# Two RMS norms' sums and factor spreading as f32r products of exact ones, with the token sums picked on VectorE and the second norm's consumers placed later

**Trace summary.** The page is one execution under the profiler, slowest core; times in us unless marked ns, Lnnn a source line. Parts: engine busy times, 40 slices in busy tenths (PEclk is TensorE's granted clock), DMA queues, the critical chain, the costliest instruction groups (busy, mean ns, idle before and its releaser), DMA issues.

```text
span 374.0 us, 6367 instructions; the slowest of 8 cores (372.3 to 374.0 us)
## 1 busy us (share of the span) xinstructions
PE 365.0 (98%) x2501; PEld 338.4 (90%) x2501; DVE 267.6 (72%) x412; ACT 215.5 (58%) x349; POOL 42.4 (11%) x68
## 2 busy tenths in 40 slices
PE   7999999999999999999999999999999999999994
PEld 6787788898999999999999999999999998888883
DVE  3685569588777786655799999988888887445322
ACT  3772795888355536545486668666566655434313
POOL 1002104200233350011332000000000000000001
PEclk9999999999999999999999999999999999999999
DMA  7999533355656425656554466875555545565302
GB/s 168 304 281 267 201 115 112 112 170 173 167 159 234 167 64 188 194 183 223 167 174 134 157 195 199 209 209 198 168 178 191 195 170 169 184 209 166 115 2 112
DMA packets 19470, 65.29 MB, mean 175 GB/s; under 512 B 2288, under 2 KB 3696, under 8 KB 19312
## 3 DMA queue, kind: packets, MB, share of 16 engines
q1 hardware_dynamic: 19008, 64.34, 54.6%
q10 hardware_dynamic: 432, 0.53, 0.4%
HBM read 63.82 MB, written 1.05 MB: 173 GB/s over the span
## 4 chain that ended last, share of the span: by engine, by line
PE 88%; DMA 7%; DVE 2%; issue 1%; ACT 1%; SPq 0%; POOLq 0%; POOL 0%; DVEq 0%
PE ps L811 84%; DMA w_raw<-weights 7%; PE ps L859 1%; DVE w_lo L479 1%; ACT w_hi L322 1%; PE ps L860 1%; PE ps L1018 0%; PE ps L841 0%; DVE diag L488 0%; PE ps L874 0%; PE ps L872 0%; DVE scratch L585 0%; DVE w_lo L609 0%; ACT w_hi L369 0%; POOLq L71 0%
## 5 line engine op out<-in xcount | busy, mean ns | idle before, releaser
L479 DVE TENSOR_TENSOR w_lo<-w_raw,w_hi 128x1024 fp32r<-128x1024 f32 x112 | 138.7, 1242 | 70.4 <-ACT w_hi L322 70.0
L322 ACT ACTIVATE w_hi<-w_raw 128x1024 fp32r<-128x1024 f32 x112 | 117.8, 1055 | 95.7 <-PE ps L811 83.4
L811 PE MATMUL ps<-operand_a,w_hi 128*128 128x258 f32 x768 | 138.4, 282 | 0.0
L811 PEld LDWEIGHTS ps<-operand_a,w_hi 128*128 128x128 f32 x768 | 119.0, 189 | 0.0
L811 PE MATMUL ps<-operand_a,w_lo 128*128 128x258 f32 x384 | 108.8, 283 | 0.0
L811 PE MATMUL ps<-operand_b,w_hi 128*128 128x258 f32 x448 | 82.2, 284 | 0.0
L811 PEld LDWEIGHTS ps<-operand_a,w_lo 128*128 128x128 f32 x384 | 72.5, 189 | 0.0
L811 PEld LDWEIGHTS ps<-operand_b,w_hi 128*128 128x128 f32 x448 | 69.3, 189 | 0.3
L811 PE MATMUL ps<-operand_b,w_lo 128*128 128x258 f32 x224 | 63.1, 282 | 0.0
L811 PE MATMUL ps<-w_hi,operand_c 128*128 128x512 f32 x176 | 55.7, 395 | 0.0
L811 PE MATMUL ps<-w_hi,operand_a 128*128 128x512 f32 x168 | 53.3, 396 | 0.8 <-DVE w_lo L479 0.8
(11 more groups left out here) (103 smaller groups left out, 304.3 us busy)
## 6 DMA issues: line engine op xcount, KB each, us to landing
w_raw<-weights SPq DMA_DIRECT2D x112, 512.0 KB, 3.6
x<-x_t SPq DMA_DIRECT2D x8, 192.0 KB, 8.3
w_raw<-weights SPq DMA_DIRECT2D x4, 256.0 KB, 6.3
row<-v_bias SPq DMA_DIRECT2D x1, 1024.0 KB, 12.0
b_s<-gate_bias SPq DMA_DIRECT2D x1, 516.0 KB, 13.4
row<-out_gain SPq DMA_DIRECT2D x1, 512.0 KB, 5.9
out<-scratch ACTq DMA_DIRECT2D x2, 256.0 KB, 2.5
ws<-gate_w SPq DMA_DIRECT2D x1, 256.0 KB, 12.4
```

Of the source, the lines that this page charges most:

```text
L322: nc.scalar.activation(w_hi[:, p % SPLIT, :], w_raw[:, p % RAW, :], ACT.Copy).then_inc(w_hi_ready, 1)
L479: nc.vector.tensor_tensor(w_lo[:, p % SPLIT, :], w_raw[:, p % RAW, :], w_hi[:, p % SPLIT, :].bitcast(f32), ALU.subtract).then_inc(w_ready, 1)
L811: mm = nc.tensor.matmul(out_ap, left[l], right[r], start=first and n == 0, stop=last and n == 2)
```

**Starting point.**

| | before |
|---|---|
| time, median of 3 runs | 376.25 us (375.53 to 392.36) |
| the profiled execution | 375.68 us, span 374.0 us on the slowest core |
| granted TensorE clock | 0.996 to 0.999 of full speed on all cores |
| TensorE busy | 365.0 us (98%) |
| VectorE, ScalarE, GpSimd busy | 267.6 (72%), 215.5 (58%), 42.4 us (11%) |
| TensorE's share of the chain that ended last | 88%, 84% of the span in L811 (`product`) |
| VectorE's split of a panel (L479) | 1242 ns each, 112 times |
| ScalarE's split of a panel (L322) | 1055 ns each, 112 times |

**Task.**

```python
def rms_norm(x, g):
    xf = x.astype(jnp.float32)
    y = xf * lax.rsqrt(jnp.mean(xf * xf, axis=-1, keepdims=True) + EPS)
    return (y * g.astype(jnp.float32)).astype(x.dtype)

def mixer_gmlp(h, w_in, b_in, v_norm_g, w_s, b_s, w_out):
    z = jax.nn.gelu(h @ w_in + b_in)
    u, v = jnp.split(z, 2, axis=-1)
    v = rms_norm(v, v_norm_g)
    ...
    v = jnp.einsum('gts,bcsgd->bctgd', ws, v) + b_s.T[:, :, None]
    return (u * v) @ w_out

def conv_ffn(h, w_up, conv_w, conv_b, w_down):
    z = causal_dwconv(h @ w_up, conv_w) + conv_b
    g, v = jnp.split(z, 2, axis=-1)
    return (jax.nn.silu(g) * v) @ w_down

x = x + mixer_gmlp(rms_norm(x, a_norm_g[0]), ...)
x = x + conv_ffn(rms_norm(x, ffn_norm_g[0]), ...)
return rms_norm(x, final_norm_g)
```

**Change tried.** For each of the two norms, the squares (already added up over the eight feature tiles) are split into a high and a low part, and two products with a 128x128 matrix of ones put every token's sum on all partitions. VectorE picks each token's sum from them by a product with the identity and a reduction. The factors' diagonal is split in the same way and spread by two f32r products. The first spreading stands after panel 9 instead of panel 6, the second after the fourth Z panel instead of the second; `Z_LAG` is 4 instead of 2, and the steps of `h` move. The high and low parts use the end of `operand_c`. Left out below: the new semaphores, and a cast in one memset.

```diff
     HALF_COLS = COLS // 2
-    Z_LAG = 2
+    SPREAD_AFTER = 9
+    Z_SPREAD_AFTER = 3
+    Z_LAG = 4
     WARM_UPS, WARM_COLS = 17, HALF_COLS
...
         normed = sb("normed", [P, 2, WIDE])
+        picked = normed[:, :, :].rearrange("p i n -> p (i n)")[:, 0:CH * P].rearrange("p (c n) -> p c n", c=CH)
+        ss_token = sb("ss_token", [P, CH])
         squares = sb("squares", [P, COLS])
...
         ident = sb("ident", [P, P])
-        ones = sb("ones", [P, P])
-        diag = sb("diag", [P, WIDE])
+        ones = sb("ones", [P, P], f32r)
+        sq = operand_c[:, :, FT * TOKENS:FT * TOKENS + CH * P]
+        diag = operand_c[:, :, FT * TOKENS:FT * TOKENS + WIDE]
         r_wide = sb("r_wide", [P, 2, WIDE])
...
-        SUM_BANKS, NORM_BANKS = (6, O_BANKS[6]), (7, O_BANKS[7])
+        SUM_BANKS, NORM_BANKS = (6, O_BANKS[6]), (V_BANKS[1][2], O_BANKS[7])
...
         V_LO = {8: (0, 1), 9: (2, 3), 10: (4, 5), 12: (6, 7), 13: (8,)}
-        H_STEPS = {8: (0,), 9: (1,), 10: (2, 3), 11: (4,), 12: (5,), 13: (6,), 14: (7,)}
-        WS_PARTS = ((OWN, P, 0), (0, P, HALO), (0, P, HALO + P))
+        H_STEPS = {10: (0,), 11: (1, 2), 12: (3,), 13: (4, 5), 14: (6,), 15: (7,)}
+        H2_STEPS = {0: (0, 1), 1: (2,), 2: (3,), 3: (4,), 4: (5,), 5: (6,), 6: (7,)}
+        X_PARTS = ((OWN, P, 0), (0, P, HALO), (0, P, HALO + P))
+        X_WINDOWS = (0, P, 2 * P)
...
+            def squares_hi(squares_of):
+                nc.scalar.activation(sq[:, 0, 0:squares_of.shape[-1]], squares_of, ACT.Copy).then_inc(sq_hi_ready, 1)
+            def diag_hi(r, parts):
+                for c, (t0, t1, col) in enumerate(parts):
+                    nc.scalar.activation(diag[:, 0, col:col + t1 - t0], ident[:, t0:t1], ACT.Copy,
+                                         scale=r[:, c:c + 1]).then_inc(diag_hi_ready, 1)
             act.dma_start(par[:, 0:2 * KT], scales).then_inc(gains_loaded, 16)
...
+                if p == Z0:
+                    act.wait_ge(x2_summed, KT - 1)
+                    squares_hi(x2_sq[:, 0, :])
+                if p == Z0 + 2:
+                    act.wait_ge(root_ready, 3)
+                    diag_hi(r_x2, X2_PARTS)
                 for n in DRAIN_BEFORE.get(p, ()):
                     v_drain(*divmod(n, CH))
+                if p == SPREAD_AFTER - 1:
+                    act.wait_ge(ident_made, 2)
+                    act.wait_ge(sums_done, 1)
+                    act.wait_ge(root_ready, 1)
+                    diag_hi(r_x, X_PARTS)
                 if p == U0 + 1:
...
                     v_drain(*divmod(n, CH))
+                if p == SUM_AFTER - 1:
+                    act.wait_ge(x_summed, Q)
+                    squares_hi(x_sq[:, 0, :])
...
-                if 0 <= j + 1 < KT:
-                    if j + 1 == 0:
-                        act.wait_ge(w_used, Z0)
-                    h_hi(h_ffn, j + 1, g_ffn, KT + j + 1)
+                for k in H2_STEPS.get(j, ()):
+                    h_hi(h_ffn, k, g_ffn, KT + k)
...
-            def spread(r, parts):
+            def squares_lo(squares_of, which):
+                cols = squares_of.shape[-1]
+                dve.wait_ge(sq_hi_ready, which + 1)
+                nc.vector.tensor_tensor(sq[:, 1, 0:cols], squares_of, sq[:, 0, 0:cols].bitcast(f32),
+                                        ALU.subtract).then_inc(sq_ready, 1)
+            def pick(windows, which):
+                dve.wait_ge(sums_done, which + 1)
+                for c, t in enumerate(windows):
+                    nc.vector.tensor_tensor(picked[:, c, :], ps[:, SUM_BANKS[which], t:t + P], ident[:, :],
+                                            ALU.mult).then_inc(norm_picked, 1)
+                dve.wait_ge(norm_picked, (CH + 1) * which + CH)
+                nc.vector.tensor_reduce(ss_token[:, :], picked, mybir.AxisListType.X, ALU.add).then_inc(norm_picked, 1)
+                dve.wait_ge(norm_picked, (CH + 1) * (which + 1))
+            def diag_lo(r, parts, which):
                 for c, (t0, t1, col) in enumerate(parts):
-                    nc.vector.tensor_scalar(diag[:, col:col + t1 - t0], ident[:, t0:t1], r[:, c:c + 1], None,
-                                            ALU.mult).then_inc(diag_ready, 1)
+                    dve.wait_ge(diag_hi_ready, CH * which + c + 1)
+                    nc.vector.scalar_tensor_tensor(out=diag[:, 1, col:col + t1 - t0], in0=ident[:, t0:t1],
+                                                   scalar=r[:, c:c + 1], in1=diag[:, 0, col:col + t1 - t0].bitcast(f32),
+                                                   op0=ALU.mult, op1=ALU.subtract).then_inc(diag_ready, 1)
...
                 if p == Z0:
-                    dve.wait_ge(sums_done, 2)
-                    mean_of(mean_x2[:, :], ps[:, SUM_BANKS[1], 0:CH], D)
-                    dve.wait_ge(root_ready, 3)
-                    spread(r_x2, X2_PARTS)
+                    squares_lo(x2_sq[:, 0, :], 1)
                 if p == Z0 + 1:
+                    pick(X2_WINDOWS, 1)
+                    mean_of(mean_x2[:, :], ss_token[:, :], D)
+                if p == Z0 + 3:
+                    diag_lo(r_x2, X2_PARTS, 1)
+                if p == Z0 + Z_LAG:
                     dve.wait_ge(norm_spread, 2)
...
                     x_lo(p + SPLIT)
-                if p == SUM_AFTER:
-                    dve.wait_ge(sums_done, 1)
-                    mean_of(mean_x[:, :], ps[:, SUM_BANKS[0], 0:CH], D)
                 if p == SUM_AFTER + 1:
                     dve.wait_ge(ident_made, 2)
+                    pick(X_WINDOWS, 0)
+                    mean_of(mean_x[:, :], ss_token[:, :], D)
+                if p == SUM_AFTER + 2:
                     dve.wait_ge(root_ready, 1)
-                    spread(r_x, WS_PARTS)
                     dve.wait_ge(b_v_loaded, 16)
-                if p == SUM_AFTER + 2:
+                if p == SPREAD_AFTER:
+                    diag_lo(r_x, X_PARTS, 0)
+                if p == SPREAD_AFTER + 1:
                     dve.wait_ge(norm_spread, 1)
...
                     nc.vector.tensor_tensor(x_sq[:, 0, :], x_sq[:, 0, :], x_sq[:, 1, :], ALU.add).then_inc(x_summed, 1)
+                if p == SUM_AFTER - 1:
+                    squares_lo(x_sq[:, 0, :], 0)
                 for n in V_LO.get(p, ()):
...
-                if 0 <= j + 1 < KT:
-                    h_lo(h_ffn, j + 1, g_ffn, KT + j + 1)
+                for k in H2_STEPS.get(j, ()):
+                    h_lo(h_ffn, k, g_ffn, KT + k)
                 if 2 <= j <= UP and j % 2 == 0:
...
-            def sum_squares(bank, squares_of, windows):
-                for c, t in enumerate(windows):
-                    mm = nc.tensor.matmul(ps[:, bank, c:c + 1], squares_of[:, t:t + P], ones[:, 0:1],
-                                          start=True, stop=True)
-                mm.then_inc(sums_done, 1)
-            def spread_norm(bank):
-                nc.tensor.matmul(ps[:, bank, 0:WIDE], ones[:, :], diag[:, :], start=True, stop=True).then_inc(norm_spread, 1)
+            def over_partitions(bank, operand):
+                for s in range(2):
+                    mm = nc.tensor.matmul(ps[:, bank, 0:operand.shape[-1]], ones[:, :], operand[:, s, :],
+                                          start=s == 0, stop=s == 1)
+                return mm
...
                     if k == 0 and f == 2:
-                        pe.wait_ge(*((mean_ready, 1), (r_wide_ready, 1), (v_biased, 1))[c])
+                        if c == 0:
+                            pe.wait_ge(mean_ready, 1)
+                        if c == CH - 1:
+                            pe.wait_ge(v_biased, 1)
                     if k == 0 and f == 3:
...
                 if k == SUM_AFTER:
-                    pe.wait_ge(x_summed, Q)
-                    sum_squares(SUM_BANKS[0], x_sq[:, 0, :], range(0, CH * P, P))
-                if k == SUM_AFTER + 1:
-                    pe.wait_ge(diag_ready, CH)
-                    spread_norm(NORM_BANKS[0])
+                    pe.wait_ge(sq_ready, 1)
+                    over_partitions(SUM_BANKS[0], sq).then_inc(sums_done, 1)
...
                     mm.then_inc(w_used, 1)
+                    if p == SPREAD_AFTER:
+                        pe.wait_ge(v_biased, 2 * CH)
+                        pe.wait_ge(diag_ready, CH)
+                        over_partitions(NORM_BANKS[0], diag).then_inc(norm_spread, 1)
...
                                  (lambda k: pe.wait_ge(h_ready, KT + k + 1)) if j == EARLY else None)
-                if j == 0:
-                    pe.wait_ge(x2_summed, KT - 1)
+                if j == 1:
+                    pe.wait_ge(sq_ready, 2)
                     pe.wait_ge(x2_done, KT)
-                    sum_squares(SUM_BANKS[1], x2_sq[:, 0, :], X2_WINDOWS)
-                if j == 1:
+                    over_partitions(SUM_BANKS[1], sq[:, :, 0:WIDE]).then_inc(sums_done, 1)
+                if j == Z_SPREAD_AFTER:
                     pe.wait_ge(diag_ready, 2 * CH)
```

(8 more changed lines are left out.)

**Outcome.** New time over old: 1.072, so slower.

The changed kernel takes 402.58 us (median of 5 runs) against 375.53 us (5 runs of the kernel before beside them): the ratio is 1.072, with a 95% interval of 1.0704 to 1.0736. It is slower by 27 us; 395 us, in a range of 383 to 401, were forecast.

What follows compares the result with a forecast made beforehand. TensorE was taken to bound the kernel. First norm and U (-1.1 + 0.6 + 4.2 + 3.8 = +7.5 us) and Z (+4 + 9.5 = +13.5 us) gave about +20 us: 395 us, range 383 to 401.

Steps and rivals of the forecast that it cites:

- The Z period: From the 19th Z panel: splits and taps need 3.6 us beside one 2.88 us panel, costing 9.5 us over 25 panels.
- Z's late start: Up to the 19th Z panel: VectorE's scaling starts 4.6 us later, PSUM banks come free late; some 4 us, saving included.
- the saving: On TensorE over both norms: old sums and spreadings cost about 2.9 us, new products about 1.1, so 1.8 us saved.
- The two waits in V and U: TensorE waits 4.2 us for the first diagonal's low part and 3.8 us for the last h tile.
- The first sums: At the first norm's sums: the low part of the squares comes after panel 8's split, about 0.6 us late.

**Why the prediction was right about the direction and missed the size.**

**The outcome's main cause.** The kernel got 27 us slower by waits of TensorE that the places of the moved steps make, and by the clock that it lost after two of them. With three such places put right (the first diagonal's low part and the last h tile a step earlier, each late Z tile ahead of its step's weight split) and every new product kept, cores took 377.8 to 378.6 us, against 396.2 to 400.8 of the changed kernel and 372.3 to 374.0 before: some 21 of the 27 us are order, not work. The largest single part is in Z. Since `Z_LAG` is 4, the split that stands ahead of the taps of tile j waits until TensorE has used panel j + 4, where it was j + 2, and those taps free the bank for panel j + 6. With each Z tile handled ahead of that split, TensorE ran 26 panels in 75.2 us instead of 84.4. A run with `Z_LAG` back at 2 was not made.

**The Z period: right, and to size.** The prediction said that from the 19th Z panel on, the release of a bank stands behind a split that must wait for the panel two before the one that needs the bank, and that 3.6 us of ScalarE and VectorE don't fit beside one panel of 2.88 us, which costs 9.5 us. Measured are 6.53 us for two panels instead of 5.76, 9.5 us in all; with each Z tile handled ahead of the split, they were gone (75.2 us for the 26 panels, which would be 74.9 at 2.88 us each).

**Z's late start: near in size, its cause argued.** Some 4 us up to the 19th Z panel were forecast. The wait ahead of the second spreading (1.5 us) and the panels after it (4.3 us), less the second norm's share of the saving (0.6 us), make 5.2. The reason given was VectorE's scaling, which starts 4.6 us later with the same work, so that PSUM banks come free late; no run moved that start by itself. In the wait of 1.5 us is the root on GpSimd, which took 1.77 us instead of the 0.86 of before.

**The two waits in V and U: right.** For TensorE's waits ahead of the first spreading and ahead of the first U panel's last h tile, 4.2 and 3.8 us were forecast, and 4.1 and 3.2 measured. The first is the low part of the diagonal behind ScalarE's drains, both engines' splits and two v tiles; the second the last h tile behind two drains. With the low part made a step earlier and the h tile in step 14 instead of 15, both fell under 0.5 us.

**The first sums: a wait that wasn't there.** 0.6 us were put down for the low part of the squares, which stands behind a weight split on VectorE. It was ready at 31.0 us and TensorE came at 32.1: that split began at 29.3 us, not at 31.2 as on the slowest core of before, from which the forecast was read. The other seven cores of before had begun it at 28.5 to 29.8 us, so this was one core's late weights and no property of the kernel.

**The step that failed: waits were priced at their own length.** The sum for the first norm and U was -1.1 (saving) + 0.6 (first sums) + 4.2 + 3.8 (the two waits) = +7.5 us, with every product before and after at the same speed. The trace of before had 2.4 GHz throughout (granted clock 0.996 to 0.999), and the prediction took that along unsaid. In the changed kernel TensorE stood still for 4.1 us and was then granted 1.2 GHz for a while, and again after the wait of 3.2 us: 108 wide products took 27.3 us instead of 25.0, 75 narrow ones 11.9 instead of 9.0, with the spreading 5.8 us together. Of these 5.2 are the clock and 0.5 TensorE's start behind a wait, at nothing in the sum as well: at the full clock the spreading behind a wait takes 0.50 us instead of 0.77, the 75 products 9.3 instead of 11.9. The forecast up to the 19th Z panel was 7.5 + 4 = 11.5 us and the measurement is 13.0 + 4.3 = 17.3, 5.8 us more; the other misses nearly cancel, among them the saving, forecast at 1.8 us (2.9 less 1.1) and measured at 1.6 (2.7 less 1.1). A smaller slip came on top: the terms add up to +21 us, and 395 us stands for 19.5. That the clock is a cost of its own was shown by filling the two waits with 36 unread products: the granted clock stayed at 2.4 GHz and the cores took 394.2 to 395.5 us, the slowest 5 us less, with the other engines' steps where they were.

The Trainium skill, "TensorE: Matmul & The Clock Gate", in Part 1 (The HAM clock gate), tells of this gate: "the default state is throttled, and activity releases the throttle", with 1.2 GHz as the idle state and 2.4 GHz as the busy one. The traces agree in the main: the clock fell in the idle stretches or within about 1.5 us behind them (on core 5, TensorE worked again from 86.5 us on, and the mean clock was 1.00 from 82 to 88 us and 0.79 from 88 to 96), and came back once TensorE had worked for some microseconds. By that page alone the two waits would have been candidates for a penalty on top, which the forecast didn't weigh.

**What to carry to other kernels.**

- Where one engine's loop does both a prefetch that waits for the bottleneck's progress and a release that the bottleneck waits for, put the release first; the prefetch has the ring's depth to be late, the release had one panel here, and the order alone was worth 9 to 11 us.
- When work is moved to a later step, go through what stands ahead of it on every engine's queue in that step: a product saved on TensorE (1.6 us here in all) is gone at the first such wait.
- A TensorE wait of a few microseconds in a saturated kernel costs its length and may cost the low clock after it, here some 2.6 us more each on the slowest core; if the wait can't go, unread products in it can be worth it (5 us on the slowest core for 36 of them).

**What the runs showed of the hardware.**

- Not every long wait costs the clock. The wait of 3.2 us ahead of U's last h tile was the same on all eight cores of the changed kernel, but core 2 kept 2.4 GHz after it and had done with its 75 narrow products in 9.3 us, where core 7 took 11.9. Core 2 was the fastest core (396.2 us, mean clock 0.993), core 7 the slowest (400.8 us, 0.983). Core 2's chain there:

```profile
52.97 26.54 PE ps L865 x108
85.22 9.27 PE ps L865 x75
```

- The waits of up to 1.2 us in Z, 13 of them with panels of work between, and the wait of 1.5 us at the second norm left the clock at 2.4 GHz (1.00 in every window from 180 to 340 us).
- A tiny GpSimd instruction took twice as long beside VectorE. The root of 128x3 elements took 0.87 us at the first norm and 1.77 us at the second, where VectorE's split had begun 0.17 us earlier (timeline of the changed kernel, core 7):

```profile
36.25 0.87 POOL L814 TENSOR_TENSOR r_x<-mean_x,minus_half 128x3 f32<-128x3 f32 x1 [34.44 <-DVE mean_x L515]
...
196.96 1.22 DVE L511 TENSOR_TENSOR w_lo<-w_raw,w_hi 128x1024 fp32r<-128x1024 f32 x1
197.13 1.77 POOL L814 TENSOR_TENSOR r_x<-mean_x,minus_half 128x3 f32<-128x3 f32 x1 [5.07 <-DVE mean_x L515]
```

The Trainium skill, "SBUF — State Buffer", under "Who interferes with whom", says that a VectorE instruction with two SBUF inputs contends with a GpSimd instruction that reads SBUF, and that whoever comes second waits. The trace agrees: the split has two such inputs, and 0.9 us more is close to what was left of it (1.05 us). In the kernel before, where VectorE stood waiting for the second root, it took 0.86 us. No run here took the split away from the changed kernel to show it.
